# Gates of the last segment ahead of the output projection, and a reordered first step, in a gated-linear-attention stage

## The edit

In steps 5 and 6 (`GATES`) the two gate matmuls `z(3, ...)` are issued ahead of the output projection of tile i-1 instead of behind it. In step 0 TensorE issues the update of tile 1 right behind the first read-out, ahead of the first half of tile 1's output gate; ScalarE casts the halves of that state ahead of the halves of the output gate; and VectorE scales only output weight 3 ahead of the state of tile 1, and weights 4 to 7 behind the gating of tile 0 (before: 3 to 5 ahead, 6 and 7 behind). The work itself is the same.

```diff
--- before.py
+++ after.py
@@ -779,19 +779,21 @@
             value(i + 1)
             if not i:
                 read(0)
+                update(1)
             gate_out(i + 1, 0)
-            update(i + 1)
+            if i:
+                update(i + 1)
             gate_out(i + 1, 1)
             last_segment(i, 0)
             last_segment(i, 1)
+            if i in GATES:
+                for q in range(2):
+                    pe.wait_ge(self.v_s, 8 * i + 10 + 2 * q)
+                    z(3, 2 * GATES[i] + q, 4 + q)
             if i >= 1:
                 for n in range(2):
                     pe.wait_ge(self.v_of, 4 * i + 2 * n + 2)
                     out(i - 1, n, own(i)[n])
-            if i in GATES:
-                for q in range(2):
-                    pe.wait_ge(self.v_s, 8 * i + 10 + 2 * q)
-                    z(3, 2 * GATES[i] + q, 4 + q)
         read(15)
 
         pe.wait_ge(self.v_s, 128)
@@ -1100,10 +1102,16 @@
                 squares(0)
             for n in NORMS.get(i, [])[:1]:
                 self.act_stat(n, 0, powed=True)
-            gate_out(i + 1, 0)
-            cast(2 * i + 2, 0)
-            gate_out(i + 1, 1)
-            cast(2 * i + 2, 1)
+            if i:
+                gate_out(i + 1, 0)
+                cast(2 * i + 2, 0)
+                gate_out(i + 1, 1)
+                cast(2 * i + 2, 1)
+            else:
+                cast(2, 0)
+                gate_out(1, 0)
+                cast(2, 1)
+                gate_out(1, 1)
             cast(2 * i + 3, 0)
             cast(2 * i + 3, 1)
             if ("g", 0) in EXTRA.get(i, []):
@@ -1390,8 +1398,7 @@
             weight_out(kc)
         state(0, 0)
         state(0, 1)
-        for kc in range(3, 6):
-            weight_out(kc)
+        weight_out(3)
         state(1, 0)
         state(1, 1)
         for i in range(NTT - 1):
@@ -1399,8 +1406,8 @@
                 scan(3, GATES[i - 1])
             gated(i)
             if i == 0:
-                weight_out(6)
-                weight_out(7)
+                for kc in range(4, 8):
+                    weight_out(kc)
                 dve.wait_ge(self.v_wo, 8)
                 unmask()
             else:
```

## The computation

```python
def _gla_mixer(x, w_in, w_gate_up, b_gate, gn, w_out):
    # chunk-causal GLA: every frame of chunk c reads the gated state after the end of chunk c
    proj = x @ w_in                                          # (B, S, 3088)
    q, k, v, r, gl = jnp.split(proj, SPLITS_A, axis=-1)
    log_a = jax.nn.log_sigmoid((gl @ w_gate_up + b_gate).astype(jnp.float32)) / GATE_NORMALIZER
    ...
    cum = jnp.cumsum(log_a, axis=2)                          # within-chunk log decay, chunks of 64
    tot = cum[:, :, -1]
    k_dec = k * jnp.exp(tot[:, :, None] - cum)
    upd = jnp.einsum('bnlhk,bnlhv->nbhkv', k_dec, v)
    def step(state, inp):
        q_c, d_c, u_c = inp
        state = d_c[..., None] * state + u_c                 # S_c = diag(G_c) S_{c-1} + U_c
        return state, jnp.einsum('blhk,bhkv->blhv', q_c, state)
    ...
    o = o * lax.rsqrt(jnp.mean(o * o, axis=-1, keepdims=True) + RMS_EPS)   # per head
    o = o.reshape(bsz, seq, VALUE_DIM) * gn.astype(jnp.float32) * jax.nn.silu(r.astype(jnp.float32))
    return o.astype(x.dtype) @ w_out

def reference(x, ...):                                       # x (8, 2048, 1024) float32
    for i in range(2):
        h = _rmsnorm(x, a_norm[0] if i == 0 else b_norm[0])
        x = x + (_gla_mixer(h, ...) if i == 0 else _short_conv_mixer(h, ...))
        h = _rmsnorm(x, f_norm[i])
        x = x + _conv_ffn(h, f_w_up[i], f_conv[i], f_w_down[i])   # d_ff 2816
    return _rmsnorm(x, final_norm)
```

## The kernel as it stood

| what | value |
|---|---|
| time, median of 3 runs | 1436.1 us (1435.85 to 1439.14) |
| the profiled execution, its own time | 1437.12 us |
| its span, slowest core (all cores 1431.2 to 1435.5) | 1435.5 us |
| PE busy | 1402.4 us (98%) |
| VectorE (DVE) busy | 823.7 us (57%) |
| ScalarE (ACT) busy | 611.5 us (43%) |
| granted TensorE clock, the slowest core, mean | 0.992 |
| chain that ended last | PE 91%, DMA 4%, the rest 1% or less each |

### Profiler output for the unedited kernel

How to read it: one execution, slowest core, us unless ns; L and a number is a source line. 1 busy time by engine, 2 the same in 40 slices (tenths; PEclk the granted TensorE clock), 3 DMA queues, 4 the chain that set the end, 5 groups by cost and what they waited for, 6 DMA issues and landing times.

```text
span 1435.5 us, 19470 instructions; the slowest of 8 cores (1431.2 to 1435.5 us)
## 1 busy us (share of the span) xinstructions
PE 1402.4 (98%) x6690; PEld 632.8 (44%) x6690; DVE 823.7 (57%) x1041; ACT 611.5 (43%) x1049; POOL 137.8 (10%) x224
## 2 busy tenths in 40 slices
PE   7989899999999999999999999999999999999998
PEld 3434344444444444444444444444444444444443
DVE  5746656665543555455685555675554355545567
ACT  6646666644410442044453333355441044204454
POOL 5212212211000010001000001000100001000100
PEclk9989999999999999999999999999999999999999
DMA  9985323725230233033455333346203203311314
GB/s 223 193 158 105 72 54 67 131 60 87 39 59 6 39 52 59 1 45 52 55 92 74 45 45 59 58 90 103 46 14 59 31 15 52 59 21 24 52 59 176
DMA packets 136961, 98.04 MB, mean 68 GB/s; under 512 B 83361, under 2 KB 120481, under 8 KB 136866
## 3 DMA queue, kind: packets, MB, share of 16 engines
q0 software_dynamic: 50880, 57.91, 25.3%
q1 hardware_dynamic: 85984, 38.90, 12.6%
q10 hardware_dynamic: 2, 0.00, 0.0%
HBM read 117.99 MB, written 8.39 MB: 88 GB/s over the span
## 4 chain that ended last, share of the span: by engine, by line
PE 91%; DMA 4%; SPq 1%; ACT 1%; POOL 1%; issue 1%; DVE 0%; ACTq 0%; DVEq 0%; POOLq 0%
PE PS L848 42%; PE PS L871 21%; PE PS L892 12%; PE PS L711 6%; PE PS L905 4%; PE PS L766 4%; DMA wring<-a_w_in 3%; SPq L333 1%; PE PS L623 1%; DMA X<-gl_of 1%; PE PS L758 1%; PE PS L742 1%; DMA X<-x 0%; ACT ffn_ga L1045 0%; POOL wring L472 0%
## 5 line engine op out<-in xcount | busy, mean ns | idle before, releaser
L848 PE MATMUL PS<-xn,wring 128*128 128x512 bf16 x2816 | 609.1, 379 | 0.0
L848 PEld LDWEIGHTS PS<-xn,wring 128*128 128x128 bf16 x2816 | 275.4, 98 | 332.3 <-issue 0.2
L871 PE MATMUL PS<-wring,hh 128*128 128x512 bf16 x1408 | 304.9, 379 | 0.0
L1214 DVE TENSOR_TENSOR X<-X,PS 128x512 f32<-128x512 f32 x256 | 173.5, 685 | 147.5 <-PE PS L871 118.4
L871 PEld LDWEIGHTS PS<-wring,hh 128*128 128x128 bf16 x1408 | 137.8, 98 | 166.1
L1156 ACT ACTIVATE ffn_ga<-ffn_ga 128x1024 f32<-128x1024 f32 x88 | 93.0, 1056 | 246.6 <-DVE ffn_ga L1450 246.6
L1454 DVE TENSOR_TENSOR hh<-ffn_ga,PS 128x1024 bf16<-128x1024 f32 x88 | 107.5, 1221 | 118.3 <-ACT ffn_ga L1156 118.3
L892 PE MATMUL PS<-xn,wring 128*128 128x512 bf16 x768 | 165.9, 379 | 0.0
L892 PEld LDWEIGHTS PS<-xn,wring 128*128 128x128 bf16 x768 | 75.1, 98 | 90.6
L1147 ACT ACTIVATE ffn_ga<-PS,gl_mask 128x1024 f32<-128x1024 f32 x44 | 49.0, 1114 | 138.4 <-PE PS L848 138.4
L1147 ACT ACTIVATE ffn_ga<-PS,vecs_sb 128x1024 f32<-128x1024 f32 x44 | 49.0, 1113 | 135.8 <-PE PS L848 135.8
(11 more groups left out here) (105 smaller groups left out, 994.4 us busy)
## 6 DMA issues: line engine op xcount, KB each, us to landing
wring<-f_w_up POOLq DMA_DIRECT2D x14, 1024.0 KB, 13.8
wring<-f_w_down POOLq DMA_DIRECT2D x44, 256.0 KB, 9.2
X<-x SPq DMA_DIRECT2D x16, 512.0 KB, 4.4
out<-X SPq DMA_DIRECT2D x16, 512.0 KB, 2.6
wring<-f_w_up POOLq DMA_DIRECT2D x8, 768.0 KB, 10.4
wring<-b_w_in POOLq DMA_DIRECT2D x12, 512.0 KB, 9.1
wring<-a_w_in POOLq DMA_DIRECT2D x8, 512.0 KB, 28.4
X<-x POOLq DMA_DIRECT2D x8, 512.0 KB, 21.0
```

The costliest lines, as they stand in the source:

```text
L848: ins = mm(self.PS[:, b0 + t, :], w[:, kc, jb * 128:(jb + 1) * 128], self.XN[:, kc, c:c + 512], start=(kc == 0), stop=(kc == KC - 1))
L871: ins = mm(self.PS[:, PB[k % 8], :], self.H[:, c, i * 128:(i + 1) * 128], self.row(("d", layer, t, c))[:, n * 512:(n + 1) * 512], start=(c ...
L1214: self.nc.vector.tensor_tensor(xs, xs, self.PS[:, b, :], ALU.add).then_inc(self.v_add, 1)
```

## A guess before measuring

TensorE was taken as nearly always busy where the change acts, its waits carrying to the end. Gains of 4.0 + 2.5 + 3.3 = 9.8 us, less 0.8 us, gave 1427.1 us; range 1423.5 to 1432 us.

## Timing with the edit

Run time stayed within half a per cent, down by 0.18%.

| | before | after |
|---|---|---|
| time, median | 1437.51 us | 1434.23 us |
| ratio after to before, 95% interval | | 0.9982 [0.9975, 0.9989] |
| profiled execution: spans of the cores | 1431.2 to 1435.5 us | 1428.0 to 1432.7 us |

By the ratio the change gains 2.6 us of 1437.5 (1.6 to 3.6): faster, but by a good quarter of the 9 us forecast, and outside the range. Some executions of every kernel here, the one before included, are 140 to 290 us longer with the cores of one die or both at a lower clock; the ratios leave them out, the medians count them.

What follows compares the result with a forecast made beforehand.

Steps and rivals of the forecast that it cites:

- The read-out of tile 1 can come 4.7 us earlier: Step one: freed of the weight ahead of tile 1's state, the read-out comes at about 93 instead of 97.74 us.
- The transposes move forward by 3.3 us: Step one: tile 0's transposes, behind weight 6 with more scalings before it, move forward by only about 3.3 us.
- The next gating moves with them: Step one: the next gating, which waited for the transposes until 105.64 us, moves too; 3.3 of 4.7 us stay.
- The gates of step 5 gain 4.0 us: Step 5: gate chain about 2.5 us earlier, 0.8 of the 3.27 us wait left, matmuls spared 1.5 us; 4.0 us.
- The gates of step 6 gain 2.5 us: Step 6: VectorE's states lag TensorE and the gates wait for them, so only 2.5 us is expected.
- The 0.8 us taken off for new short waits: Allowance of 0.8 us subtracted from the summed gain of 9.8 us for new short waits.
- The forecast of how the change could end slower: Early gates wait, projections run at low clock (3 us more each), step one only shifts its wait: about 1442 us; slower 0.05.

## Review

### Why the prediction was wrong

**The main cause.** The change as a whole gained 2.6 us because its two parts work against each other. Moving the gates ahead of the projection, alone, gained 4.6 us (1432.5 us). The reordered first step gave part of it back: from the first to the third read-out (read-outs 0 and 2) it took 24.7 us in place of 23.4, mean of the cores. What costs there is that output weights 4 and 5 are scaled behind the first gating. With those two scalings put back and all else kept, the same stretch took 21.5 us and the kernel 1431.5 us: the transposes of tile 0 were issued 1.3 us earlier, and from their issue to the next gating it took 1.7 us less.

**"The read-out of tile 1 can come 4.7 us earlier": sized from one core.** The forecast took the slowest core's wait of 6.95 us, and on that core the read-out did come 4.6 us earlier, counted from read-out 0. On the seven others it had waited only 3.4 us, since there the late weights had held up nothing. After the change it waited 2.1 us everywhere: 1.3 us less, plus the one core's delay.

**"The transposes move forward by 3.3 us": wrong on all but that core.** The forecast named the mechanism, the queue that holds the transposes behind weight 6. On the slowest core they did move, by 3.5 us. On the others, but for one, the gating of tile 0 came only 1.3 us earlier, and two more scalings of some 0.7 us stood behind it, so the transposes were issued 10.4 us behind the first read-out as before (six cores before, seven after; mean of all 11.1 before, 10.6 after).

**"The next gating moves with them": wrong, and this is the step that turned a gain into a loss.** It took the time from issue to landing to be fixed. On the slowest core, where the transposes came 3.5 us earlier, the next gating came only 0.9 us earlier; as a mean of the cores it came 1.15 us later. The scaling of weight 5 releases the first x load, so with that scaling moved back both loads went out less than two microseconds ahead of the transposes. From issue to the next gating it took 7.6 us in place of 5.9, mean of the cores. With the transposes put ahead of the loads it took 3.4 us. The Trainium skill says, in DMA: Bandwidth & Descriptors, Queues, rings and completion order, that on each DMA engine descriptors are consumed in ring order; the fall from 7.6 to 3.4 us agrees. Five of the eight cores then waited 2.9 to 5.9 us ahead of the first projection and ran it at the low clock, 5.3 to 6.1 us in place of 3.6 (granted clock 0.58 of full over the longest of them, 1.00 on a core that had waited 1.5 us). That low clock cost little itself: read-out 2 came 6.5 us behind the gating of tile 1 on four of these cores and 7.3 us on the fifth, and 6.3 us on the three at full clock, which waited for the cast of the next state instead. The late gating is what counts.

**"The gates of step 5 gain 4.0 us": right.** They gained 3.5. ScalarE's idle time ahead of its table load vanished, the wait for the value copy fell from 3.27 to 0.76 us (0.8 forecast), and no core ran at the low clock behind it, where seven of eight had. The table load itself took 1.28 us before and after; the Trainium skill's figure for the load itself, in ScalarE: Activation LUTs, What ACT_TABLE_LOAD costs, is about 1283 ns, and the trace agrees.

**"The gates of step 6 gain 2.5 us": oversized.** They gained 0.9. The wait for the value copy fell from 3.28 to only 2.11 us, since the gates there have to wait for VectorE's states (0.3 us) and ScalarE takes them only behind its last state cast. A 2.1 us wait still lets the clock fall: six of eight cores ran the matmuls behind it at the low clock (four of eight before, behind the longer wait). A step with the drop took 19.0 us, without it 17.4, at the same wait. So the drop that vanished from step 5 stayed in step 6, on two cores more than before.

**The sum.** Forecast 4.0 + 2.5 + 3.3 less 0.8, 9 us; shown by the stages 3.5 + 0.9 - 1.3 = 3.1 us; timed 2.6. The 0.8 us taken off for new short waits was too little: ahead of the first projection alone the cores waited 1.0 to 5.9 us, where they had waited 0 to 1.4. That the time fell at all is due to the gates. The forecast of how the change could end slower put the harm in the gates; it lay in step one.

### What to carry to other kernels

Before a wait is used as a price, look at it on every core: the slowest core's page also shows what is peculiar to that core (6.95 us of wait here, 3.4 on the seven others), and the others will not gain it. When work is moved behind other work, follow the semaphore counts that it raises into the DMA queues that wait for them: a load that is released later can land right in front of the critical transfer. Where a queue's order is fixed by the program, the critical transfer belongs ahead of loads that can wait: with the transposes put first in the queue, so that the waits of the loads no longer held them, the stretch from the first to the third read-out fell from 24.7 to 20.0 us and the kernel was by the ratio 6.9 us faster than before. The loads behind it pay: with the transposes ahead of them but issued at about the old time, ScalarE waited 1.2 to 4.6 us for tile 12 of x, the stretch took 21.5 us, and the kernel was only 3.6 us faster than before.

### What was not expected of the hardware

The same wait had either outcome for TensorE's clock. Behind 2.1 us of waiting in step 6, with the whole change, core 0 ran low and core 3 did not. Busy time of each engine by stretch, after, matmuls behind that wait (window, us, PE busy, then the granted clock as a share of 2.4 GHz, the DMA engines' share and GB/s; the row of core 3 has all engines):

```profile
182.60:188.00 5.40, 5.02 (x22) 0.68 0.23 43
...
182.10:187.90 5.80, 4.47 (x26) 1.99 (x27) 3.05 (x9) 4.92 (x11) 1.96 (x5) 1.00 0.06 12
```

On core 0 the mean is 0.68, a part at 1.2 GHz and the rest at 2.4; on core 3 all of it is at 2.4 GHz. Over the five kernels with the gates moved, the clock fell behind this same wait on two to seven of the eight cores, each time at a cost of about 1.6 us. What decides between the two was not tried, and stays open.
